# Layer 1's attention in one-bank steps with scores three ahead, and moved recurrence gates in layer 0's down projections

**Profile.** How to read it: one execution, slowest core, us unless ns; L and a number is a source line. 1 busy time by engine, 2 the same in 40 slices (tenths; PEclk the granted TensorE clock), 3 DMA queues, 4 the chain that set the end, 5 groups by cost and what they waited for, 6 DMA issues and landing times.

```text
span 1763.6 us, 25898 instructions; the slowest of 8 cores (1757.4 to 1763.6 us)
## 1 busy us (share of the span) xinstructions
PE 1624.7 (92%) x8408; PEld 763.5 (43%) x8408; DVE 814.8 (46%) x1167; ACT 904.0 (51%) x1694; POOL 96.2 (5%) x116
## 2 busy tenths in 40 slices
PE   4899799998999998998999997887999999999998
PEld 2444344443444443443444443444444444444443
DVE  5568745554941334543543536543683142241422
ACT  5546689997941344444443556557783032231321
POOL 0100000000002001000000111000000000000000
PEclk9899999999999999999999998999999999999999
DMA  9999999999999753454453440001514354454542
GB/s 280 115 118 108 155 110 108 108 160 173 126 221 206 203 191 120 147 212 143 144 176 135 151 148 24 13 1 48 179 53 174 144 198 160 167 185 150 194 164 96
DMA packets 84067, 251.66 MB, mean 143 GB/s; under 512 B 7889, under 2 KB 53730, under 8 KB 64610
## 3 DMA queue, kind: packets, MB, share of 16 engines
q1 hardware_dynamic: 35296, 195.63, 33.5%
q0 software_dynamic: 48448, 54.37, 26.3%
q10 hardware_dynamic: 194, 0.02, 0.0%
HBM read 279.69 MB, written 61.87 MB: 194 GB/s over the span
## 4 chain that ended last, share of the span: by engine, by line
PE 75%; ACT 10%; issue 6%; DVE 5%; DMA 2%; ACTq 0%; DVEq 0%; SPq 0%
PE psum L1005 23%; PE psum L965 22%; PE psum L867 3%; PE psum L850 3%; PE psum L905 3%; PE psum L739 3%; PE psum L1050 2%; ACT arena L1159 2%; PE psum L757 2%; PE psum L1097 2%; PE psum L929 2%; ACT arena L1500 1%; PE psum L726 1%; PE psum L667 1%; PE psum L1073 1%
## 5 line engine op out<-in xcount | busy, mean ns | idle before, releaser
L965 PE MATMUL psum<-hT,wbuf 128*128 128x512 bf16 x2048 | 449.0, 381 | 1.7 <-DVE arena L1847 1.7
L1005 PE MATMUL psum<-wbuf,mixT 128*128 128x512 bf16 x2048 | 448.7, 380 | 0.0
L1005 PEld LDWEIGHTS psum<-wbuf,mixT 128*128 128x128 bf16 x2048 | 200.6, 98 | 240.6 <-issue 2.0
L965 PEld LDWEIGHTS psum<-hT,wbuf 128*128 128x128 bf16 x2048 | 200.2, 98 | 240.4 <-issue 4.7
L1870 DVE TENSOR_TENSOR mixT<-ftmp 128x512 bf16<-128x512 f32 x256 | 176.2, 691 | 245.9 <-ACT ftmp L1427 245.9
L1427 ACT ACTIVATE ftmp<-psum 128x512 f32<-128x512 f32 x256 | 151.9, 597 | 260.4 <-PE psum L965 258.8
L1324 ACT ACTIVATE arena<-psum,ncum_p 128x512 bf16<-128x512 f32 (+1 forms) x320 | 171.8, 660 | 12.4 <-PE psum L852 7.2
L867 PE MATMUL psum<-arena,x_tm 128*128 128x512 bf16 (+1 forms) x320 | 111.7, 350 | 12.4 <-DVE arena L1740 5.7
L905 PE MATMUL psum<-wbuf,mixT 128*128 128x512 bf16 x512 | 118.1, 387 | 1.4 <-issue 1.3
L1500 ACT ACTIVATE arena<-psum 128x1024 bf16<-128x1024 f32 (+2 forms) x88 | 72.0, 844 | 56.1 <-PE psum L1076 38.1
L1607 DVE SCALAR_TENSOR_TENSOR arena<-x_tm,sr,arena 128x1024 bf16<-128x1024 f32 x64 | 81.7, 1279 | 40.6 <-ACT sr L1166 21.0
(11 more groups left out here) (185 smaller groups left out, 1888.1 us busy)
## 6 DMA issues: line engine op xcount, KB each, us to landing
wbuf<-wsb SPq DMA_DIRECT2D x145, 1024.0 KB, 4.9
wsb<-w_up POOLq DMA_DIRECT2D x16, 1024.0 KB, 49.1
wsb<-w_dn POOLq DMA_DIRECT2D x16, 1024.0 KB, 56.5
x_tm<-x SPq DMA_DIRECT2D x28, 512.0 KB, 16.4
xsp<-x_tm SPq DMA_DIRECT2D x16, 512.0 KB, 8.3
x_tm<-xsp SPq DMA_DIRECT2D x16, 512.0 KB, 13.1
wsb<-w_in POOLq DMA_DIRECT2D x7, 1024.0 KB, 39.4
out<-x_tm POOLq DMA_DIRECT2D x12, 512.0 KB, 5.7
```

The costliest lines, as they stand in the source:

```text
L965: ins = e.matmul(banks[(2, 0, 1)[f % 3]][:, :], lhsT=wb(i)[:, c, tok(f % 4)], rhs=hT[:, c, blk(n)], start=(c == 0), stop=(c == 7))
L1005: ins = e.matmul(banks[4 + t4][:, :], lhsT=uT[:, f, tok(t4)], rhs=wb(i)[:, f8, :], start=(fg == 0 and f8 == 0), stop=(fg == 3 and f8 == 7))
```

**Timings so far.**

- time, median of 3 runs: 1769.82 us (1767.68 to 1770.35)
- the profiled execution: 1765.18 us, span of its slowest core 1763.6 us
- busy: TensorE, ScalarE, VectorE: 1624.7, 904.0, 814.8 us
- granted TensorE clock, mean by core: 0.980 to 0.985
- exponentials of layer 1's attention: 88, from 1074.6 to 1243.9 us
- output projection of layer 1 begins: 1245.5 us

**Computes.**

```python
# x: (8, 2048, 1024) float32, two layers; layer 0 has GLA + forgetting attention, layer 1:
h = rmsnorm(x, norm_w[1, 0])
c_q, c_k, c_v, d_gate, d_in = split(h @ w_in_odd)                  # 512 each
out_c = chunk_rel_attention(c_q, c_k, c_v, rel_bias)               # 8 heads of 64
out_d = rglru_mixer(d_gate, d_in, conv_w, conv_b, w_a, b_a, w_x, b_x, lam)
x = x + rmsnorm(concat([out_c, out_d]) @ w_out_odd, norm_w[1, 1])
# every layer then:
h = rmsnorm(x, norm_w[layer, 2])
x = x + rmsnorm(square(relu(h @ w_up)) @ w_down, norm_w[layer, 3])   # d_ff 4096

def chunk_rel_attention(q, k, v, rel_bias):   # chunks of 64 queries; keys: own chunk + 8 before
    s = einsum('bcqhd,bckhd->bchqk', q_chunks, k_band) * 64 ** -0.5
    s = s + rel_bias[:, clip(distance, -128, 128) + 128]
    p = softmax(where(valid, s, min))
    return einsum('bchqk,bckhd->bcqhd', p, v_band)

def rglru_mixer(gate_in, x_in, ...):
    xc = causal_conv(x_in, width 4) + conv_b
    r = sigmoid(blockdiag(xc, w_a) + b_a);  i = sigmoid(blockdiag(xc, w_x) + b_x)
    a = exp(8 * r * log_sigmoid(lam))
    h = scan(h = a * h + sqrt(1 - a * a) * i * xc)                  # along time
    return h * gelu(gate_in)
```

**Patch.** Attention of layer 1: a step is now at most 512 columns in one bank, 18 steps a head and 144 in all; four banks and four tiles of probabilities are used in turn, the scores are issued three steps ahead of the values, and the 192 projection matmuls of head pairs 1 to 3 are spread singly over the steps. The numerator and the denominator are copied out of PSUM separately, so that the two heads of a pair stand on both halves of the partitions, and logarithm, exponential and product are done by pair in blocks of 512 columns. Layer 0's down projections: the gates of the recurrence stand after other groups of 8 matmuls, and the work of ScalarE and VectorE that belongs to them is reordered. Three tiles of x are reloaded earlier.

```diff
...
         MM = car.take([512], F32)
-        den = Carver(2 * 4096, xz, 4 * 4096).take([T], F32)
         lru_out = [Carver(t * 4096, xz, (t + 1) * 4096).take([4, 512], BF16) for t in (0, 4, 5)]
-        stage = [Carver(t * 4096, xz, (t + 2) * 4096).take([T], F32) for t in (4, 12)]
+        ca_n, ca_d = [Carver(t * 4096, xz, (t + 2) * 4096).take([T], F32) for t in (4, 12)]
         v2 = Carver(6 * 4096, xz, 12 * 4096).take([NT * 4, 3, 64], BF16)
...
...
         car = Carver()
-        PT5 = [car.take([1024], BF16) for _ in range(2)]
+        PT5 = [car.take([512], BF16) for _ in range(4)]
         qT2 = [car.take([2, T], BF16)]
...
...
             if nb == 0:
-                CA_UNITS += [(nb, 1024, [(0, 0, 4, 0), (1, 1, 3, 512), (3, 3, 1, 896)]), (nb, 256, [(2, 2, 2, 0)])]
+                CA_UNITS += [(nb, 512, [(0, 0, 4, 0)]), (nb, 512, [(1, 1, 3, 0), (3, 3, 1, 384)]), (nb, 256, [(2, 2, 2, 0)])]
             else:
-                CA_UNITS += [(nb, 1024, [(b, 0, 4, 0), (b - 1, 0, 4, 512)]),
-                             (nb, 1024, [(b - 4, 0, 1, 0), (b - 2, 0, 3, 128), (b - 3, 0, 2, 512), (b + 2, 2, 2, 768)]),
+                CA_UNITS += [(nb, 512, [(b, 0, 4, 0)]), (nb, 512, [(b - 1, 0, 4, 0)]),
+                             (nb, 512, [(b - 4, 0, 1, 0), (b - 2, 0, 3, 128)]), (nb, 512, [(b - 3, 0, 2, 0), (b + 2, 2, 2, 256)]),
                              (nb, 512, [(b + 1, 1, 3, 0), (b + 3, 3, 1, 384)])]
         CU = len(CA_UNITS)
+        N_CA = 8 * CU
+        CA_START = [min(i for i, un in enumerate(CA_UNITS) if un[0] == nb) for nb in range(NB)]
         CA_END = [max(i for i, un in enumerate(CA_UNITS) if un[0] == nb) + 1 for nb in range(NB)]
+
         GBANK = (3, 1, 2, 0)
-        CA_P = {(0, 10): (1, 0, 0)}
-        for _u, _g in zip((1, 2, 3, 4, 6, 7, 9), ((1, 0, 1), (1, 1, 0), (1, 1, 1), (1, 2, 0), (1, 2, 1), (1, 3, 0), (1, 3, 1))):
-            CA_P[1, _u] = _g
-        for _s in range(2, 6):
-            for _i, _u in enumerate((1, 4, 6, 9)):
-                CA_P[_s, _u] = (_s // 2 + 1, 2 * (_s % 2) + _i // 2, _i % 2)
+        CGROUPS = [(hp, n, which) for hp in range(1, 4) for n in range(NB) for which in range(2)]
+        CFEED = [0] * N_CA
+        _due = [2 * CU * hp + CA_START[n] - 2 for hp, n, which in CGROUPS]
+        _need = [8 * (i + 1) for i in range(24)]
+        _at, _given = CU - 1, 0
+        while _given < 192:
+            _i = max((i for i in range(24) if _need[i] > _given), key=lambda i: ((_need[i] - _given) / max(1, _due[i] - _at), -i))
+            for _K in range(_at, _due[_i]):
+                CFEED[_K] += (_need[_i] - _given) * (_K + 1 - _at) // (_due[_i] - _at) - (_need[_i] - _given) * (_K - _at) // (_due[_i] - _at)
+            _at, _given = _due[_i], _need[_i]
+        assert sum(CFEED) == 192
+        CFED = [sum(CFEED[:K]) for K in range(N_CA + 1)]
+        CEVAC_AT = {}
+        for _i, _g in enumerate(CGROUPS):
+            _K = min(K for K in range(N_CA) if CFED[K + 1] >= 8 * (_i + 1))
+            CEVAC_AT.setdefault(_K, []).append(_g)
 
...
...
                     sp.wait_ge(S["mg"], 16)
-                    e.dma_start(out=x_tm[:, 1, :], in_=xsp[tok(1), :]).then_inc(s_x0[1], 16)
+                    sp.wait_ge(S["hl"], 16)
+                    for tt in range(1, 4):
+                        e.dma_start(out=x_tm[:, tt, :], in_=xsp[tok(tt), :]).then_inc(s_x0[tt], 16)
                 for n in range(NB):
...
...
                             if l == 1:
-                                for tt in range(2, NT):
+                                for tt in range(4, NT):
                                     e.dma_start(out=x_tm[:, tt, :], in_=xsp[tok(tt), :]).then_inc(s_x[tt // 4], 16)
...
...
 
-            GATE_AT = {0: (0, 0), 1: (0, 1), 4: (1, 0), 5: (1, 1), 8: (2, 0), 9: (2, 1), 16: (3, 0), 17: (3, 1)}
+            GATE_AT = {2: (0, 1), 6: (1, 0), 8: (1, 1), 12: (2, 0), 14: (2, 1), 19: (3, 0), 21: (3, 1)}
 
...
...
 
-            def ca_proj(hp, n, which):
+            def ca_proj_one(hp, n, which, c):
                 k = 8 * hp + 2 * n + which
...
...
                     pe.wait_ge(S["cqe"], k - 1)
+                ins = e.matmul(banks[(6 if hp == 0 else 0) + which][:, :], lhsT=wb(i)[:, c, tok(hp)], rhs=hT[:, c, blk(n)], start=(c == 0), stop=(c == 7))
+                if c == 7:
+                    ins.then_inc(S["cp"], 1)
+
+            def ca_proj(hp, n, which):
                 for c in range(8):
-                    ins = e.matmul(banks[(6 if hp == 0 else 0) + which][:, :], lhsT=wb(i)[:, c, tok(hp)], rhs=hT[:, c, blk(n)], start=(c == 0), stop=(c == 7))
-                ins.then_inc(S["cp"], 1)
-
-            def ca_qk(s, u):
+                    ca_proj_one(hp, n, which, c)
+
+            def ca_qk(K):
+                s, u = K // CU, K % CU
                 nb, width, pieces = CA_UNITS[u]
-                U = s * CU + u
                 hp = s // 2
-                bk = 2 + 2 * (U % 2)
+                out = banks[2 + K % 4]
                 pe.wait_ge(S["qz"], 4)
...
                 pe.wait_ge(S["cqe"], 8 * hp + 2 * nb + 2)
-                if U >= 2:
-                    pe.wait_ge(S["cpt"], U - 1)
+                if K >= 4:
+                    pe.wait_ge(S["cpt"], K - 3)
                 else:
...
                     pe.wait_ge(S["he"], PRE[1, 0] + 16)
-                for kt, t0, nt, col in pieces:
-                    out = banks[bk + col // 512]
-                    c0 = col % 512
+                for kt, t0, nt, c0 in pieces:
                     q0 = 4 * nb + t0
...
...
 
-            def ca_pv(s, u):
+            def ca_pv(K):
+                s, u = K // CU, K % CU
                 nb, width, pieces = CA_UNITS[u]
-                U = s * CU + u
                 g = 4 * s + nb
                 pe.wait_ge(S["cvv"], 4 * nb + 4)
-                pe.wait_ge(S["cpt"], U + 1)
-                first = u == 0 or CA_UNITS[u - 1][0] != nb
-                last = CA_END[nb] == u + 1
+                pe.wait_ge(S["cpt"], K + 1)
+                first = u == CA_START[nb]
+                last = u + 1 == CA_END[nb]
                 if first:
...
                 for kt, t0, nt, col in pieces:
-                    ins = e.matmul(banks[6 + g % 2][:, t0 * 128:(t0 + nt) * 128], lhsT=v_ones(kt, s), rhs=PT5[U % 2][:, col:col + nt * 128],
+                    ins = e.matmul(banks[6 + g % 2][:, t0 * 128:(t0 + nt) * 128], lhsT=v_ones(kt, s), rhs=PT5[K % 4][:, col:col + nt * 128],
                                    start=(first and (kt, t0) == pieces[0][0:2]), stop=(last and (kt, t0) == pieces[-1][0:2]))
...
...
             ca_proj(0, 3, 1)
-            ca_qk(0, 0)
-            for s in range(8):
-                for u in range(CU):
-                    if u + 1 < CU:
-                        ca_qk(s, u + 1)
-                    elif s < 7:
-                        ca_qk(s + 1, 0)
-                    if s == 0 and u in (0, 1):
-                        lru_gate(14, u)
-                    if s == 0 and u in (6, 9):
-                        lru_gate(15, (u - 6) // 3)
-                    if (s, u) in CA_P:
-                        ca_proj(*CA_P[s, u])
-                    ca_pv(s, u)
+            for K in range(N_CA + LAG):
+                if K < N_CA:
+                    ca_qk(K)
+                    if K in (1, 4):
+                        lru_gate(14, K // 4)
+                    if K in (12, 15):
+                        lru_gate(15, (K - 12) // 3)
+                    for m in range(CFED[K], CFED[K + 1]):
+                        ca_proj_one(*CGROUPS[m // 8], m % 8)
+                if K >= LAG:
+                    ca_pv(K - LAG)
 
...
...
                         lru_xh(i0 + 2)
-                        lru_ln(i0 + 1)
-                        lru_root(i0 + 1)
-                        lru_r(i0 + 2)
-                        lru_i(i0 + 2)
-                        lru_xh(i0 + 3)
                     for t4 in range(4):
...
...
                         e.activation(out=junk[1][:, 0:512], in_=banks[4 + t4][:, :], func=AF.Square, scale=1.0 / 32, accum_out=ys0[:, t4:t4 + 1]).then_inc(S["os0"], 1)
+                        if lru and t4 == 0:
+                            lru_ln(i0 + 1)
+                            lru_root(i0 + 1)
                     act.wait_ge(S["os0"], 16 * l + 4 * n + 4)
...
                     if lru:
+                        lru_r(i0 + 2)
+                        lru_i(i0 + 2)
+                        lru_xh(i0 + 3)
                         lru_ln(i0 + 2)
...
...
 
-            def ca_exp(s, u):
-                nb, width, pieces = CA_UNITS[u]
-                U = s * CU + u
-                bk = 2 + 2 * (U % 2)
-                act.wait_ge(S["cqk"], U + 1)
-                if U >= 2:
-                    act.wait_ge(S["cpv"], U - 1)
-                e.activation(out=PT5[U % 2][:, 0:width], in_=two(bk)[:, 0:width], func=AF.Exp).then_inc(S["cpt"], 1)
-
-            def den_ln(s, cols, k, ready):
-                po = slice(s % 2 * 64, s % 2 * 64 + 64)
```

(172 more changed lines are left out.)

**Predicted.** Layer 1's attention was taken as bound by TensorE waiting for the exponential, with one step in flight. Saving 28 us there and 9 at layer 0's gates gave 1733 us, range 1718 to 1750.

**Effect.** New time over old: 0.9701, so faster.

The kernel after takes 1716.39 us (median of 4 runs, 1716.03 to 1716.73) against 1769.82 us for the kernel before (1767.68 to 1770.35): ratio 0.9701, 95% interval 0.9682 to 0.972, that is 53 us less. The profiled executions differ by 49.0 us in span (1763.6 to 1714.6). Executions in which one die ran at a lower clock and took longer are left out of the times and ratios here.

The account below looks back on a forecast made before the run.

Parts of the forecast that it names:

- the moved gates: Layer 0's down projections: waits of 15.0 us fall to about 4, 11 saved, 9 after delayed bank releases.
- a clock that still dips: Layer 1's attention: 4 us added to the summed 138 us for a lowered TensorE clock, giving 142.
- its tail: Layer 1's attention: 3 us counted after the last 36 steps.
- its middle and last steps: Layer 1's attention: 90 steps with projection matmuls, TensorE bound, 90 us; then 36 without, ScalarE bound, 25 us.
- its base: Layer 1's attention before the change: taken as 170 us, against which the new 142 us were set.
- What binds the attention: Layer 1's attention: TensorE waits 31.0 us for the exponential, because only one step's scores are in flight.
- The layer 0 attention as a model: Layer 0's attention already works this way at 0.54 us an exponential; layer 1's 144 steps should take 77 us.
- The sum of the attention: Layer 1's attention: 20, 90, 25 and 3 us make 138, with 4 for the clock 142 against 170: 28 less.
- The 0.53 us a step: Layer 1's attention, steps with projections: TensorE's work besides projection matmuls, 48 us over 90 steps.
- ScalarE's sum: Layer 1's attention: ScalarE's total busy time hardly moves, 112 us or so, with denominators in 16 full-height blocks.
- Earlier reload of x: Three tiles of x reloaded earlier: worth nothing or 1 us.
- The way to the slower side: Added PSUM copies and split ScalarE steps queue behind the recurrence, stalling TensorE every step: 1780 us; slower had chance 0.03.

**Why the prediction was right in its direction and too small.**

The main cause of the measured outcome is that TensorE stopped waiting for the exponential in layer 1's attention. The largest single part of that is the depth of the score queue, helped by the shorter denominator instructions. With scores one step ahead and everything else as in the new kernel, the attention took 152.5 us and not 133.0; with the denominators of three head pairs in 128x2048 instructions 144.3; with the projections in whole groups of 8, 135.0; with all three undone 172.0, against 168.2 in the old kernel. The moved gates gave the other part: with them alone put back, layer 0's MLP took 529.0 us and not 514.6, and nothing else changed.

The forecast was 1733 us, 37 less than before, and 53 less was measured. The waits that would go were the right ones; the steps that failed are sizes in the sum, all on the cautious side. With the attention read on the slowest cores they are: the moved gates, 5 us short (9 forecast, 14 measured); 4 us kept in the attention for a clock that still dips, where nothing was left to pay; its tail, 2.6 us too long; its middle and last steps, 2 us too long; its base, 1.8 us short. Together that is 15.4 of the 16 us.

- **What binds the attention: right.** The forecast said that TensorE was kept from its work by the exponential with only one step in flight. Its wait for the exponential fell from 31.0 us to 2.9, and half of that (15.4 us) was back with one step ahead.
- **The layer 0 attention as a model: right.** From its 0.54 us for an exponential of 512 columns 77 us were forecast for 144 of them; they took 78.4.
- **The sum of the attention: 28 us less forecast, 35 measured on the mean of the cores and 39 on the slowest one before.** By part, on the slowest core after: the first 17 steps took 19.6 us (20 forecast). For the rest the forecast had 90 steps with projections and 36 without, 115 us; there are 102 and 25, and it was 95.5 + 17.5 = 113.0. The 0.53 us a step that it put beside the projection matmuls stood without a row, and came out: 95.5 less 42 is 53.5 us for 102 steps. The tail of 3 us did not exist: the output projection began 0.4 us after the last value, since it needs only the first blocks' denominators.
- **The clock: 4 us were kept for it, nothing was left to pay.** The clock was 1.00 in the whole part with projections and in the last steps, and 0.91 only in the first 19.6 us, whose 20 us of forecast already held it. Over the stage it rose from 0.93 to 0.99 on the slowest cores, and the same 893 matmuls were busy 123.7 us, not 134.9. Not all of these 11.3 us are clock: the core of the kernel before that had 0.98 was busy 128.2 us, so 6.7 us are clock, and the other 4.6 us are, by estimate, overlap that the stops broke. That core still took 165.1 us, so most of the gain is idle time that went, and the clock is an addition on the cores where it had been low.
- **As far as the runs show, a single long stop brings the clock down and many short ones do not.** With one step ahead TensorE stopped 22 times for up to 1.3 us each in the last 128.5 us, and the granted clock there was 1.00 on every core. In the kernel before, after one stop of 2.08 us, 8 projection matmuls took 3.21 us that otherwise take 1.89. With three steps ahead and the long denominators, after one stop of 2.29 us, 2 of them took 1.06 us and not 0.59. The first two rows are of the kernel before, the others of the kernel with the long denominators:

```profile
1183.09 0.59 PE L1097 MATMUL psum<-arena,x_tm 128*128 128x512 bf16 x2 [2.08 <-ACT arena L1500]
...
1183.90 3.21 PE L1050 MATMUL psum<-hT,wbuf 128*128 128x512 bf16 x8
```

```profile
1147.80 0.38 PE L1063 MATMUL psum<-hT,wbuf 128*128 128x512 bf16 x1 [2.29 <-DVE arena L1957]
...
1148.88 1.06 PE L1063 MATMUL psum<-hT,wbuf 128*128 128x512 bf16 x2
```

  Not every such stop does it: on the same core of that kernel the granted clock was 1.00 in the 9 us after a stop of 2.08 us at the first pair's end. The Trainium skill, page "TensorE: Matmul & The Clock Gate", section "A second HAM failure mode: psum-queue depth-cycling", tells of a kernel whose short idle times between PSUM banks made the clock go up and down. The short stops here, up to 1.3 us, did not do that.
- **ScalarE's sum: wrong, and without effect.** It was to stay at 112 us; it fell from 113.2 to 103.5. An instruction over 2048 columns took 1.9 us on 64 partitions in the old kernel and 1.9 us on 128 with the long denominators put back, so denominators of two heads at once need half the time for a head; all of them took 31.0 us and now about 20. In the parts of the sum that ScalarE bounds, the forecast 20 and 0.69 us a step held (19.6, and 17.5 for 25 steps).
- **The base was 1.8 us short.** The stage was counted from 1075.5 us, its first score is at 1073.6.
- **The gates: 9 us forecast, 14 measured.** Waits fell from 15.0 to 4.7 us (11 saved was forecast, 10.3 came), but nothing of it came back as late bank releases, where 2 us were taken off, and some 4 us came on top: from the slowest core before to the slowest after TensorE was busy 498.4 us in this stage, not 502.6. A wait costs more than its idle time. One matmul of 512 columns lasts 0.38 us and 8 in a row last 1.89, so each starts 0.216 us after the one before, and a stop adds an estimated 0.16 us of overlap lost to the idle time shown: 14 waits became 6, about 1.3 us. And after its longest wait, 2.92 us, 8 matmuls took 2.68 us that otherwise take 1.89, and 24 took 6.07, not 5.34; the new order never waits over 1.2 us there and its clock stayed at 1.00 on this core. That is 1.5 us in all; the last 1.4 of the 4.2 us are not placed. The rows of the kernel before:

```profile
961.26 0.38 PE L950 MATMUL psum<-x_tm,arena 128*128 128x512 bf16 x1 [2.92 <-DVE x_tm L1807]
961.49 2.68 PE L1005 MATMUL psum<-wbuf,mixT 128*128 128x512 bf16 x8
963.97 0.63 PE L950 MATMUL psum<-x_tm,arena 128*128 128x512 bf16 x1
964.39 6.07 PE L1005 MATMUL psum<-wbuf,mixT 128*128 128x512 bf16 x24
```

  The Trainium skill, page "TensorE: Matmul & The Clock Gate", section "Single matmul latency", gives (398 + N) / 2.4 ns for one matmul alone, 379 ns for 512 columns. The trace has 379 too, but the profile models the end of a matmul, so this is no check of its own.
- **Earlier reload of x:** nothing or 1 us forecast; from the last value to the end it was 518.4 before and 517.0 after. It was not undone by itself.
- **The way to the slower side** (more PSUM copies and split ScalarE steps that queue in order) did not occur: VectorE was busy 90.4 us of 132.9, and on the slowest core TensorE waited for its copies once, 3.7 us, for a key copy that was there before.

All errors of size point the same way, and the time fell 1.6 us below the stated range of 1718 to 1750.

What stays open: how the 11.3 us of the long denominators divide between ScalarE's absence and the four products in a row, and whether the old kernel's units of 1024 columns cost anything by themselves; four banks hold no three of them, so that was not tried. Two steps ahead were not tried either, nor were depth and the long denominators undone as a pair.

**What to carry to other kernels.**

Where a chain of matmul, exponential, matmul leaves TensorE idle in short gaps, price the fix by idle time, plus the overlap lost at each restart, plus the matmuls that ran at a lower clock behind a long stop: here 27.7 us of idle time fell together with 11.3 us of busy time, of which 6.7 were clock. Buy the depth with smaller steps in the same banks, and cut the other long instructions of the engine in the middle to the step's size too; the three edits cost 39.0 us together and 32.8 one by one. Look also at the engine that waits for the long instruction: behind it VectorE's copies came late. With depth in place it hardly matters how finely filler matmuls are spread (2.0 us).

**What the runs showed of the hardware that was not expected.**

- 22 stops of TensorE of up to 1.3 us left the granted clock at 1.00; behind single stops of 2.08, 2.29 and 2.92 us matmuls ran at the lower of its two levels, 1.2 and not 2.4 GHz, for some us (8 of 512 columns took 3.21 us after the first and 2.68 after the last, not 1.89).
- Work on half the partitions costs what the same columns on all of them do. On ScalarE 2048 columns took 1.9 us on 64 and on 128 partitions. On VectorE copies out of PSUM took 0.69 us as 64x512 and as 128x512; the 32 extra ones were not taken out by themselves, but TensorE waited for none of them in the kernel after. The first fence is the group of the kernel before, the second the two groups of the kernel after:

```profile
L1959 DVE COPY x_tm<-psum 128x512 f32<-128x512 f32 x32 | 22.1, 689 | 22.7 <-PE psum L1097 22.3
```

```profile
L1959 DVE COPY x_tm<-psum 64x512 f32<-64x512 f32 x32 | 22.0, 688 | 0.4
L1958 DVE COPY x_tm<-psum 64x512 f32<-64x512 f32 x32 | 22.0, 686 | 15.8 <-PE psum L1113 15.5
```
